# Layer 1's weights rounded from DRAM to DRAM behind the y transposes, and q of the next pair projected ahead of K

## The chip, the cores and the metric

One Trainium2 chip, all 8 of its cores. The program is the same on each; a core computes 16 blocks of 128 tokens of one of two sequences, and two more blocks on either side that it needs for the window of its neighbours. The metric is the device time of the slowest core, in microseconds. Nothing passes between cores.

## The reference

Two layers over x, (2, 8192, 1024) float32. Each layer is one conditioned mixer:

```python
def reference(x, c, w_ada, b_ada, norm_gain, w_in, q_gain, k_gain, sink, w_s, b_s, w_out):
    cond = jax.nn.silu(c)
    for l in range(2):
        shift, scale, gate = jnp.split(cond @ w_ada[l] + b_ada[l], 3, axis=-1)
        h = _rms(x) * norm_gain[l] * (1.0 + scale[:, None, :]) + shift[:, None, :]
        q, k, v, g_attn, u, v_gm, g_gm = jnp.split(h @ w_in[l], splits, axis=-1)
        # 8 query heads, 2 key heads, window of +-128 tokens, QK norm, ALiBi, a sink per head
        attn = _windowed_gqa(q, k, v, q_gain[l], k_gain[l], sink[l])
        gm = u * (w_s[l] applied to _rms(v_gm) in chunks of 128 tokens + b_s[l])
        y = concat([attn * silu(g_attn), gm * silu(g_gmlp)])
        x = x + gate[:, None, :] * (y @ w_out[l])
    return x
```

w_in is 1024 x 2816 per layer, w_out 1024 x 1024, both float32; the kernel multiplies in bf16.

## The kernel before

The blocks are worked in pairs, 17 of them: pairs 0 to 8 in layer 0, pairs 9 to 16 in layer 1. A pair's normed and transposed input stands in one of three buffers hT. `opening` does pairs 0 and 1, `step(g)` the middle, `last` the end. In step g TensorE works on three pairs at once (`at_step`): out of the pair before (`prev`), gates, u, v of the gMLP and attention of pair `a` = g, and q of the next pair `b` = g+1; k and v of the unit after (`kvs`) come in too. A step begins with the first score of pair a and is 31.5 us long where nothing is in the way. There is no scheduler: each engine's program is the written order of calls, and an engine waits at a semaphore where the call says so. The eight banks of PSUM are named at the call: bA is bank 0, bB bank 7, bC bank 1, bD bank 2; a bank is free when the engine that reads it has signalled (`drained`). The scores use banks 3 and 4, weigh banks 5 and 6.

The calls that matter here. `out(prev, i, hf, bank)` multiplies the transposed yT of block i by half hf of Wout, 8 matmuls, and needs both halves of yT; DVE takes the bank with two operations. `qp(b, i, bank)` projects q, 8 matmuls; ScalarE squares it, DVE sums, ScalarE scales, DVE writes qx. `k_proj` projects K, ScalarE squares it (ksq), and `k_norm` is a single matmul that sums the squares into the same bank; after that ScalarE and DVE write Kn and POOL copies it to Kz (`copy_k`), which the scores of the pair's second block read.

SP's queue issues, in the written order, every transpose by DMA (`q_turn` from qx to Qz, `y_turn` from y to yT, `turn` from xr to hT), the loads and the stores of x. A step's order on it: y_turn(prev,1,1), q_turn(a,1), y_turn(prev,1,0), store(prev,0), q_turn(b,0), y_turn(a,0,0), y_turn(a,0,1), store(prev,1), turn. What is issued there passes the DMA engines in that order.

POOL issues the loads that round float32 to bf16 on the way. Layer 0's weights lie in the buffer WA, and layer 1's sections overwrite them one after the other: kv and q go to a second buffer WB in step 7, once the last pieces of the adaLN weights (`load_ada1`, 12 pieces of 1 MB in steps 2 to 6, staged in WB and spare) are used up; gg, ga and vg at the start of step 8, u at its end, each over the section of layer 0 that was used last; Wout's halves in step 9 (`load_wout`). Each of these loads reads float32 rows of 2 KB (kv 1 KB) and writes half as many bytes.

## Time and profile before

| what | value |
|---|---|
| median of 3 runs | 641.76 us (638.57 to 644.57) |
| the profiled execution | 641.67 us |
| span of its slowest core, core 1 | 640.6 us |
| spans of the eight cores | 624.9 to 640.6 us |
| TensorE busy on core 1 | 572.9 us |
| bytes moved by DMA | 93.35 MB, mean 146 GB/s |

The profile is one execution, shown for its slowest core. TensorE's matmuls overlap, so a group of eight is given 1.89 us and the next starts 1.73 us after it. PEclk is the granted share of 2.4 GHz. A wait is idle time of an engine just before an instruction, with what released it.

### The profile page before, as it was taken

What the parts mean: (1) busy time and instruction counts of PE and PEld (TensorE: products, weight loads), DVE (VectorE), ACT (ScalarE), POOL (GpSimd) and SP (SyncE); (2) the same over time, 40 slices, a digit from 0 to 9 for tenths busy, and PEclk for the clock granted to TensorE, in tenths of its full rate; (3) what the DMA queues carried; (4) which work ended last, traced back from release to release, by engine and by line L of the source; (5) the groups of instructions that cost most, each with busy time, mean ns of one, the idle gap of its engine ahead of it and who ended that gap; (6) DMA issues with size and microseconds to landing.
All of it is one profiled execution on the core that took longest, in us unless ns stands there. A gap on an engine that the chain in (4) does not pass through costs nothing.

```text
span 640.6 us, 13724 instructions; the slowest of 8 cores (624.9 to 640.6 us)
## 1 busy us (share of the span) xinstructions
PE 572.9 (89%) x4343; PEld 317.0 (49%) x4343; DVE 370.9 (58%) x799; ACT 344.5 (54%) x698; POOL 126.1 (20%) x162
## 2 busy tenths in 40 slices
...
GB/s 146 207 200 204 172 169 196 61 191 187 224 75 161 172 188 130 140 118 214 189 161 199 137 196 109 186 101 174 59 190 42 190 42 187 46 165 35 116 42 108
DMA packets 122518, 93.35 MB, mean 146 GB/s; under 512 B 100176, under 2 KB 108752, under 8 KB 121424
## 3 DMA queue, kind: packets, MB, share of 16 engines
...
q14 instruction: 33, 0.27, 0.1%
...
## 4 chain that ended last, share of the span: by engine, by line
PE 72%; DMA 14%; DVE 4%; ACT 4%; issue 3%; SPq 1%; POOL 1%; DVEq 0%; ACTq 0%; POOLq 0%
PE ps L451 39%; PE ps L551 16%; DMA sb_WA<-w_q 7%; PE ps L520 5%; DMA sb_yT<-sb_y 4%; DMA sb_Qz<-sb_qx 3%; PE ps L539 3%; PE ps L422 3%; PE ps L439 2%; PE ps L481 1%; PE ps L477 1%; ACT sb_PT L852 1%; PE ps L430 1%; DVE sb_qx L1119 1%; PE ps L398 1%
## 5 line engine op out<-in xcount | busy, mean ns | idle before, releaser
L451 PE MATMUL ps<-sb_WA,sb_hT 128*128 128x512 bf16 x1232 | 291.2, 382 | 2.9 <-DVE sb_qx L1119 1.0
L451 PEld LDWEIGHTS ps<-sb_WA,sb_hT 128*128 128x128 bf16 x1232 | 117.6, 98 | 126.4 <-issue 10.9
L852 ACT ACTIVATE sb_PT<-ps 128x512 bf16<-128x512 f32 x204 | 118.0, 595 | 53.6 <-PE ps L520 51.2
L551 PE MATMUL ps<-sb_Wout,sb_yT 128*128 128x512 bf16 x544 | 129.3, 381 | 8.3 <-DMA sb_yT<-sb_y 6.2
L1487 POOL TENSOR_TENSOR sb_wgt<-sb_sg,sb_rinv 128x512 f32<-128x512 bf16 x34 | 36.1, 1061 | 398.7 <-DVE sb_rinv L1160 398.7
L520 PE MATMUL ps<-sb_Qz,sb_Kz 128*128 128x256 bf16 x408 | 75.6, 274 | 11.4 <-DMA sb_Qz<-sb_qx 6.4
L551 PEld LDWEIGHTS ps<-sb_Wout,sb_yT 128*128 128x128 bf16 x544 | 51.9, 98 | 63.5 <-issue 11.5
L1182 DVE TENSOR_TENSOR ps<-ps,sb_gate_bc 128x512 f32<-128x512 f32 x68 | 47.3, 695 | 51.5 <-PE ps L551 51.5
L1472 POOL COPY sb_Kz<-sb_Kn 64x1536 bf16<-64x1536 bf16 (+1 forms) x40 | 55.9, 1397 | 28.1 <-DVE sb_Kn L1060 24.2
L520 PEld LDWEIGHTS ps<-sb_Qz,sb_Kz 128*128 128x128 bf16 x408 | 34.3, 98 | 37.3 <-issue 13.4
L1185 DVE TENSOR_TENSOR sb_xres<-ps,sb_xres 128x512 f32<-128x512 f32 x68 | 47.1, 692 | 7.1
L1046 DVE TENSOR_SCALAR sb_hT<-sb_hT,sb_Gc,sb_adacol 128x256 bf16<-128x256 bf16 (+1 forms) x136 | 43.5, 398 | 8.4 <-DMA sb_hT<-sb_xr 7.9
L818 ACT ACTIVATE sb_vsq<-ps 128x512 bf16<-128x512 f32 x34 | 20.3, 596 | 47.0 <-PE ps L451 47.0
L762 ACT ACTIVATE sb_xr<-sb_xres 128x1024 bf16<-128x1024 f32 x35 | 36.8, 1059 | 11.0 <-DMA sb_xres<-xin 11.0
L1119 DVE TENSOR_TENSOR sb_qx<-ps,sb_ssq 128x512 bf16<-128x512 f32 x34 | 23.5, 691 | 29.3 <-ACT sb_ssq L844 29.3
L539 PEld LDWEIGHTS ps<-sb_Vaug,sb_PT 128*128 128x128 bf16 x816 | 34.3, 98 | 11.3 <-issue 0.9
L1024 DVE TENSOR_SCALAR sb_xr<-sb_xres,sb_msb 128x1024 bf16<-128x1024 f32 x35 | 24.8, 750 | 24.9 <-ACT sb_msb L774 24.9
L1089 DVE TENSOR_TENSOR sb_vn<-ps,sb_ssv 128x512 bf16<-128x512 f32 x34 | 23.5, 692 | 26.5 <-ACT sb_ssv L826 26.5
L539 PE MATMUL ps<-sb_Vaug,sb_PT 128*128 128x65 bf16 x816 | 36.5, 194 | 0.0
L834 ACT ACTIVATE sb_qsq<-ps 128x512 bf16<-128x512 f32 x34 | 20.3, 597 | 29.5 <-PE ps L451 29.5
L1106 DVE TENSOR_REDUCE sb_ssq<-sb_qsq 128x8 f32<-128x512 bf16 x34 | 23.3, 685 | 15.7 <-ACT sb_qsq L834 15.6
L408 PE MATMUL ps<-sb_mats,sb_xr 128*128 128x128 bf16 x56 | 5.8, 265 | 29.0 <-DVE sb_xr L1024 29.0
...
## 6 DMA issues: line engine op xcount, KB each, us to landing
...
```

Source lines behind the costliest of these rows:

```text
L451: m = nc.tensor.matmul(o[:], lhsT=H[:, kc, i * 128:(i + 1) * 128], rhs=W[:, kc, :], start=(kc == 0), stop=(kc == 7))
L520: m = nc.tensor.matmul(sc4[:, :, h * 64:(h + 1) * 64], lhsT=Kz[kv][:, 2 * r + h, kplace(n, j)], rhs=Qz[p.g % 2][:, kv * 4:(kv + 1) * 4, i ...
L539: m = nc.tensor.matmul(o[:, a * 65:(a + 1) * 65], lhsT=PT[kv * 3 + r][:, a * 128:(a + 1) * 128], rhs=Vaug[:, kslot(n, j), kv, 0:65], start ...
L551: m = nc.tensor.matmul(o[:], lhsT=yT[i][:, c, :], rhs=Wout[:, hf, c, :], start=(c == 4), stop=(c == 3))
L762: nc.scalar.activation(out=xr[i][:], in_=x[:], func=AF.Square, accum_out=ssb[k][:, i:i + 1]).then_inc(s_xsq, 1)
L852: nc.scalar.activation(out=PT[kv * 3 + r][:], in_=ps[3 + t % 2][:], func=AF.Exp).then_inc(s_pt, 1)
L1046: x = nc.vector.tensor_scalar(out=to, in0=to if n.u in by_dma else tb[:, c * 256 + i0 * 128:c * 256 + i1 * 128], scalar1=Gc[:, l, kc:kc + ...
L1119: nc.vector.tensor_tensor(out=to, in0=ps[bk].rearrange("p (k a e) -> p k a e", k=2, a=4), in1=bass.AP(tensor=w.tensor, offset=w.offset, ap ...
L1182: nc.vector.tensor_tensor(out=ps[bk][:], in0=ps[bk][:], in1=gate_bc[:, p.l, cols], op=ALU.mult).then_inc(s_om, 1)
L1185: nc.vector.tensor_tensor(out=xs, in0=ps[bk][:], in1=xs, op=ALU.add).then_inc(s_oa, 1)
L1472: nc.gpsimd.tensor_copy(out=Kz[kv][half, :, c:c + n.w], in_=bass.AP(tensor=v.tensor, offset=v.offset, ap=[list(v.ap[0]), [0, 6], list(v.ap ...
L1487: nc.gpsimd.tensor_tensor(out=wgt[:, i].rearrange("p (a e) -> p a e", e=64), in0=sg[p.g % 2][:, i].rearrange("p (a e) -> p a e", e=64), in ...
```

## The change

Four edits in one.

1. Layer 1's weights are loaded in two moves. POOL copies each section from DRAM to DRAM and rounds it on the way (`round_sec`, `round_wout`): rows of 4 KB float32 become rows of 2 KB bf16 in internal tensors. SP's queue then loads the rounded section to SBUF without a cast (`load_sec`, `load_wout` of SP's program), 8 KB for each partition (kv 4 KB). The host lays the float32 sections out for it.
2. The rounds are spread: kv and q in step 3, gg in 5, ga in 6, vg and u in 7, both halves of Wout in 8. The loads on SP's queue keep the waits that they had on POOL's.
3. In steps 2 to 8 POOL waits, ahead of its loads and rounds, until y_turn(prev, 1, 0) has landed. The wait of the adaLN pieces for ga(a, 1) is dropped.
4. In `step`, qp(b, 0) moves ahead of k_proj and takes bank 0; out(prev, 1, 0) moves from there to behind score(a, 1, 0, 0), ahead of k_norm, and takes bank 1. ScalarE's and DVE's orders follow.

```diff
@@ tensor program, step(g)
             up(a, 0, bD)
             weigh(a, 0, 0)
-            out(prev, 1, 0, bA)
+            qp(b, 0, bA)
             k_proj(kvs[0], bB)
             weigh(a, 0, 1)
             score(a, 1, 0, 0)
+            out(prev, 1, 0, bC)
             k_norm(kvs[0], bB)
-            qp(b, 0, bC)
             gmlp(a, 0, bD)
@@ scalar program, step(g)
+            q_square(b, 0, bA)
             k_square(kvs[0], bB)
+            q_scale(b, 0)
             prob(a, 1, 0, 0)
             k_scale(kvs[0], bB)
-            q_square(b, 0, bC)
             prob(a, 1, 0, 1)
-            q_scale(b, 0)
@@ vector program, step(g)
             denominator(a, 0, 0)
-            out(prev, 1, 0, bA)
+            q_reduce(b, 0)
             denominator(a, 0, 1)
             invert(a, 0)
+            q_norm(b, 0, bA)
             k_place(kvs[0], bB)
-            q_reduce(b, 0)
+            out(prev, 1, 0, bC)
             mixed(a, 0, bD)
-            q_norm(b, 0, bC)
             attend(a, 0)
@@ gpsimd program
+        def round_sec(k):
+            nc.gpsimd.dma_start(out=w1_bf[k], in_=w_in1[k].rearrange("j p c -> p j c")).then_inc(d_rw[k], 16)
+
+        def round_wout(h):
+            nc.gpsimd.dma_start(out=wo1_bf[h], in_=w_out1[h].rearrange("j p c -> p j c")).then_inc(d_rwo[h], 16)
...
             weight(prev, 1)
+            if g < 9:
+                po.wait_ge(*y_moved(prev, 1, 0))
             for pc in {2: (0, 1, 2, 3), 4: (4, 5, 6, 7), 5: (8, 9), 6: (10, 11)}.get(g, ()):
-                po.wait_ge(s_ga, 2 * a.g + 2)
                 load_ada1(pc)
-            if g == 7:
-                po.wait_ge(s_ada1, 12)
-                po.wait_ge(s_ga, 2 * a.g + 2)
-                load_sec(1, "kv")
-                load_sec(1, "q")
+            for k in {3: ("kv", "q"), 5: ("gg",), 6: ("ga",), 7: ("vg", "u")}.get(g, ()):
+                round_sec(k)
             if g == 8:
-                po.wait_ge(s_q, 18)
-                load_sec(1, "gg")
-                po.wait_ge(s_gg, 18)
-                load_sec(1, "ga")
-                po.wait_ge(s_ga, 18)
-                load_sec(1, "vg")
-            if g == 9:
-                load_wout(1, 0)
+                round_wout(0)
+                round_wout(1)
             weight(a, 0)
@@ sync program
+        def load_sec(k):
+            sy.wait_ge(d_rw[k], 16)
+            nc.sync.dma_start(out=woff[1, k], in_=w1_bf[k].rearrange("p j (m n) -> p (j m) n", n=SECS[k][1])).then_inc(d_w[1, k], 16)
+
+        def load_wout(h):
+            sy.wait_ge(s_out, 35 + h)
+            sy.wait_ge(d_rwo[h], 16)
+            nc.sync.dma_start(out=Wout[:, h], in_=wo1_bf[h].rearrange("p j (m n) -> p (j m) n", m=2)).then_inc(d_wo[1][h], 16)
...
             if g == 7:
                 turn(units[10])
+                sy.wait_ge(s_ada1, 12)
+                load_sec("kv")
+                load_sec("q")
+            if g == 8:
+                sy.wait_ge(s_q, 18)
+                load_sec("gg")
+                sy.wait_ge(s_gg, 18)
+                load_sec("ga")
+                sy.wait_ge(s_ga, 18)
+                load_sec("vg")
             store(prev, 0)
...
+            if g == 8:
+                sy.wait_ge(s_vg, 18)
+                load_sec("u")
+            if g == 9:
+                load_wout(0)
+                load_wout(1)
```

TensorE in a steady step of layer 1, from weigh(a, 0, 0) on. L551 (after: L555) is out, L422 (L426) k_proj, L539 (L543) weigh, L520 (L524) a score, L430 (L434) k_norm, L451 (L455) a projection, here of q from WB. Before:

```order
L539 MATMUL ps<-sb_Vaug,sb_PT 128x65 x12
L551 MATMUL ps<-sb_Wout,sb_yT 128x512 x8
L422 MATMUL ps<-sb_hT,sb_WB 128x256 x8
L539 MATMUL ps<-sb_Vaug,sb_PT 128x65 x12
L520 MATMUL ps<-sb_Qz,sb_Kz 128x4x64 x2
L430 MATMUL ps<-sb_ksq,sb_mats 128x256
L451 MATMUL ps<-sb_WB,sb_hT 128x512 x8
```

The same place of the changed kernel:

```order
L543 MATMUL ps<-sb_Vaug,sb_PT 128x65 x12
L455 MATMUL ps<-sb_WB,sb_hT 128x512 x8
L426 MATMUL ps<-sb_hT,sb_WB 128x256 x8
L543 MATMUL ps<-sb_Vaug,sb_PT 128x65 x12
L524 MATMUL ps<-sb_Qz,sb_Kz 128x4x64 x2
L555 MATMUL ps<-sb_Wout,sb_yT 128x512 x8
L434 MATMUL ps<-sb_ksq,sb_mats 128x256
```

q and out have changed places, and out now stands between k_proj and k_norm.

POOL in step 7, from weight(prev, 1) to weight(a, 0), before. L1487 (after: L1495) is weight, L1437 the load of a section:

```order
L1487 TENSOR_TENSOR sb_wgt<-sb_sg,sb_rinv 128x512 [waits s_rd,s_sg,s_ya,s_vo]
L1437 DMA sb_WB<-w_kv 128x8x256 [waits s_ada1,s_ga]
L1437 DMA sb_WB<-w_q 128x8x512
L1487 TENSOR_TENSOR sb_wgt<-sb_sg,sb_rinv 128x512 [waits s_rd,s_sg,s_ya,s_t]
L1472 COPY sb_Kz<-sb_Kn 64x6x256 [waits s_kn,s_sc,s_t]
```

The same place of the changed kernel, where L1447 is a round and d_ya1 is the semaphore of y's transpose:

```order
L1495 TENSOR_TENSOR sb_wgt<-sb_sg,sb_rinv 128x512 [waits s_rd,s_sg,s_ya,s_vo]
L1447 DMA bf_vg<-w_vg 512x1x1024 [waits d_ya1]
L1447 DMA bf_u<-w_u 512x1x1024
L1495 TENSOR_TENSOR sb_wgt<-sb_sg,sb_rinv 128x512 [waits s_rd,s_sg,s_ya,s_t]
L1480 COPY sb_Kz<-sb_Kn 64x6x256 [waits s_kn,s_sc,s_t]
```

Two loads to SBUF have become two rounds in DRAM, behind a wait for the transpose of y.

SP's queue in step 7, from y_turn(prev, 1, 0) on, before. L1615 (after: L1610) is y_turn, L1594 (L1589) turn of unit 10, L1584 (L1579) a store of x, L1603 (L1598) q_turn:

```order
L1615 DMA_TRANSPOSE sb_yT<-sb_y 128x4x128 [waits s_ya]
L1594 DMA_TRANSPOSE sb_hT<-sb_xr 128x8x128 [waits s_vv,s_vg,s_u,s_q,s_xr]
L1594 DMA_TRANSPOSE sb_hT<-sb_xr 128x8x128 [waits s_xr]
L1584 DMA x<-sb_xres_0 128x1024 [waits s_oa]
L1603 DMA_TRANSPOSE sb_Qz<-sb_qx 128x8x128 [waits s_qx,s_sc]
```

And of the changed kernel, with L1623 the load of a rounded section:

```order
L1610 DMA_TRANSPOSE sb_yT<-sb_y 128x4x128 [waits s_ya]
L1589 DMA_TRANSPOSE sb_hT<-sb_xr 128x8x128 [waits s_vv,s_vg,s_u,s_q,s_xr]
L1589 DMA_TRANSPOSE sb_hT<-sb_xr 128x8x128 [waits s_xr]
L1623 DMA sb_WB<-bf_kv 128x2048 [waits d_rwkv]
L1623 DMA sb_WB<-bf_q 128x4096 [waits d_rwq]
L1579 DMA x<-sb_xres_0 128x1024 [waits s_oa]
L1598 DMA_TRANSPOSE sb_Qz<-sb_qx 128x8x128 [waits s_qx,s_sc]
```

Two loads now stand ahead of the store and of q's transpose for the next step.

## Rows read from the trace of the kernel before

**Rows 1.** The page's head and its first part: engines, busy us (share of span), instructions.
```profile
span 640.6 us, 13724 instructions; the slowest of 8 cores (624.9 to 640.6 us)
PE 572.9 (89%) x4343; PEld 317.0 (49%) x4343; DVE 370.9 (58%) x799; ACT 344.5 (54%) x698; POOL 126.1 (20%) x162
```

**Rows 2.** The view of the cores: span and mean granted clock of core 0.
```profile
core 0: 624.9 us, clock 0.992
```

**Rows 3.** Timeline of TensorE, core 1: start, us, group, [idle before <- releaser].
```profile
159.65 0.38 PE L520 MATMUL ps<-sb_Qz,sb_Kz 128*128 128x256 bf16 x2 [0.67 <-DMA sb_Qz<-sb_qx]
...
311.98 1.02 PE L551 MATMUL ps<-sb_Wout,sb_yT 128*128 128x512 bf16 x4 [1.50 <-DMA sb_yT<-sb_y]
...
350.81 1.86 PE L551 MATMUL ps<-sb_Wout,sb_yT 128*128 128x512 bf16 x4 [4.73 <-DMA sb_yT<-sb_y]
...
407.65 0.58 PE L520 MATMUL ps<-sb_Qz,sb_Kz 128*128 128x256 bf16 x2 [5.75 <-DMA sb_Qz<-sb_qx]
```

**Rows 4.** Windows cut at steps 7, 8, 10, 11; columns in the first line.
```profile
core 1: us, PE busy (x) PEld busy (x) DVE busy (x) ACT busy (x) POOL busy (x), PEclk, DMA share, GB/s
293.40:328.00 34.60, 31.86 (x233) 16.87 (x228) 20.97 (x44) 21.49 (x45) 7.27 (x8) 1.00 0.98 195
328.00:369.80 41.80, 36.02 (x261) 19.88 (x261) 25.48 (x66) 20.92 (x44) 8.51 (x10) 0.94 0.99 171
407.70:441.30 33.60, 33.56 (x229) 17.96 (x230) 19.38 (x43) 19.07 (x39) 5.31 (x6) 0.93 0.70 137
441.30:472.80 31.50, 31.46 (x231) 17.10 (x228) 20.62 (x44) 19.38 (x40) 5.32 (x6) 1.00 0.52 123
```

**Rows 5.** The chain that ended last, from 325 to 355 us: start, us, what.
```profile
335.38 15.30 DMA sb_yT<-sb_y
```

**Rows 6.** The DMA view, issues: count, median us from issue to landing.
```profile
sb_yT<-sb_y SPq DMA_TRANSPOSE x62, 3.1
```

**Rows 7.** Timeline of POOL: DMA issues of ada1, of w_vg, of Wout's second half.
```profile
136.08 1.66 POOL L1453 DMA_DIRECT2D sb_WB<-ada  x3 [3.81 <-PE ps L451]
...
337.25 0.89 POOL L1437 DMA_DIRECT2D sb_WA<-w_vg  x1 [1.07 <-PE ps L451]
...
395.09 0.94 POOL L1442 DMA_DIRECT2D sb_Wout<-w_out  x1
```

**Rows 8.** DMA queues from 340 to 348 us: packets, MB, share of 16 engines.
```profile
q0 software_dynamic: 1088, 1.10, 91.2%
q1 hardware_dynamic: 1093, 0.27, 35.8%
```

**Rows 9.** DMA queues from 297 to 301 us, SP's queue alone.
```profile
q1 hardware_dynamic: 303, 1.11, 91.9%
```

**Rows 10.** Timeline of TensorE in a steady step (it opens at 472.66).
```profile
491.58 0.38 PE L520 MATMUL ps<-sb_Qz,sb_Kz 128*128 128x256 bf16 x2
...
492.00 0.27 PE L430 MATMUL ps<-sb_ksq,sb_mats 128*128 128x256 bf16 x1
...
492.12 1.89 PE L451 MATMUL ps<-sb_WB,sb_hT 128*128 128x512 bf16 x8
...
494.30 0.38 PE L520 MATMUL ps<-sb_Qz,sb_Kz 128*128 128x256 bf16 x2
...
494.51 1.89 PE L551 MATMUL ps<-sb_Wout,sb_yT 128*128 128x512 bf16 x8
...
497.27 1.89 PE L451 MATMUL ps<-sb_WA,sb_hT 128*128 128x512 bf16 x8
```

**Rows 11.** Timeline of ScalarE, ksq of the same step.
```profile
491.47 0.39 ACT L804 ACTIVATE sb_ksq<-ps 128x256 bf16<-128x256 f32 x1 [1.84 <-PE ps L422]
```

**Rows 12.** Timeline of DVE, the q norm of the same step.
```profile
496.43 0.69 DVE L1119 TENSOR_TENSOR sb_qx<-ps,sb_ssq 128x512 bf16<-128x512 f32 x1 [0.27 <-ACT sb_ssq L844]
```

**Rows 13.** Timeline of SP's DMA queue, q of pair 3 in step 2.
```profile
151.95 1.65 SPq L1603 DMA_TRANSPOSE sb_Qz<-sb_qx  x1
```

**Rows 14.** DMA queues from 354 to 359 us, POOL's queue alone.
```profile
q0 software_dynamic: 900, 0.92, 116.3%
```

More of the change, by code:

```diff
@@ L102, in build_program @@
     bada_gate_d = dram("bada_gate", [DEPTH, 1, D], F32, IN)
-    w_in = {(0, k): dram("w0_" + k, [128, 8, n], F32, IN) for k, (c, n) in SECS.items()}
-    w_in.update({(1, k): dram("w1_" + k, [8, 128, n], F32, IN).rearrange("k p n -> p k n") for k, (c, n) in SECS.items()})
+    w_in0 = {k: dram("w0_" + k, [128, 8, n], F32, IN) for k, (c, n) in SECS.items()}
+    w_in1 = {k: dram("w1_" + k, [n // 128, 128, 1024], F32, IN) for k, (c, n) in SECS.items()}
     wsT_d = dram("wsT", [DEPTH, 128, 8, 128], F32, IN)
@@ L107, in build_program @@
     hot_d = dram("hot", [128, 512], BF16, IN)
-    w_out = [dram("w_out0", [2, 128, 8, 512], F32, IN)]
-    w_out.append(dram("w_out1", [2, 8, 128, 512], F32, IN).rearrange("h k p n -> h p k n"))
+    w_out0 = dram("w_out0", [2, 128, 8, 512], F32, IN)
+    w_out1 = dram("w_out1", [2, 4, 128, 1024], F32, IN)
     e_d = dram("econst", [128, 1280], BF16, IN)
     x1_d = dram("x1", [NB * 128, D], F32, "Internal")
+    w1_bf = {k: dram("bf1_" + k, [128, n // 128, 1024], BF16, "Internal") for k, (c, n) in SECS.items()}
+    wo1_bf = [dram(f"bf1_out{h}", [128, 4, 1024], BF16, "Internal") for h in range(2)]
     out_d = dram("out", [OWN * 128, D], F32, "ExternalOutput")
@@ L208, in build_program @@
     d_w = {(l, k): sem(f"d_w{l}{k}") for l in range(DEPTH) for k in SECS}
+    d_rw = {k: sem("d_rw" + k) for k in SECS}
+    d_rwo = [sem(f"d_rwo{h}") for h in range(2)]
     d_wo = [[sem(f"d_wo{l}_{h}") for h in range(2)] for l in range(DEPTH)]
@@ L1434, in earlier @@
             done[signal] += 1
-        def load_sec(l, k):
-            nc.gpsimd.dma_start(out=woff[l, k], in_=w_in[l, k]).then_inc(d_w[l, k], 16)
-        def load_wout(l, h):
-            if l:
-                po.wait_ge(s_out, 35 + h)
-            nc.gpsimd.dma_start(out=Wout[:, h], in_=w_out[l][h]).then_inc(d_wo[l][h], 16)
+        def load_sec(k):
+            nc.gpsimd.dma_start(out=woff[0, k], in_=w_in0[k]).then_inc(d_w[0, k], 16)
+        def load_wout(h):
+            nc.gpsimd.dma_start(out=Wout[:, h], in_=w_out0[h]).then_inc(d_wo[0][h], 16)
+        def round_sec(k):
+            nc.gpsimd.dma_start(out=w1_bf[k], in_=w_in1[k].rearrange("j p c -> p j c")).then_inc(d_rw[k], 16)
+        def round_wout(h):
+            nc.gpsimd.dma_start(out=wo1_bf[h], in_=w_out1[h].rearrange("j p c -> p j c")).then_inc(d_rwo[h], 16)
         def load_x(n):
@@ L1517, in step @@
                 copy_k(n, 1)
-            if g == 8:
-                po.wait_ge(s_vg, 18)
-                load_sec(1, "u")
-            if g == 9:
-                load_wout(1, 1)
         def opening():
@@ L1624, in refill, with load_sec, load_wout @@
                 load_x(n, i)
+        def load_sec(k):
+            sy.wait_ge(d_rw[k], 16)
+            nc.sync.dma_start(out=woff[1, k], in_=w1_bf[k].rearrange("p j (m n) -> p (j m) n", n=SECS[k][1])).then_inc(d_w[1, k], 16)
+        def load_wout(h):
+            sy.wait_ge(s_out, 35 + h)
+            sy.wait_ge(d_rwo[h], 16)
+            nc.sync.dma_start(out=Wout[:, h], in_=wo1_bf[h].rearrange("p j (m n) -> p (j m) n", m=2)).then_inc(d_wo[1][h], 16)
         def opening():
```

13 lines of the change are left out of this document (3 added, 10 removed).

## Prediction

> **What bounds the kernel now.** I read the views in this order. The page gives TensorE busy for 89% of the 640.6 us span of core 1, the slowest [rows 1]; the execution was timed at 641.67 us, so 1.1 us lie outside the span, and it stands with the median of 641.76. The view of the cores shows that the same program takes 624.9 us on core 0 [rows 2]: 15.7 us of core 1's time are not work. The timeline of TensorE names its waits for transposes by DMA: 0.67 us for Qz at the start of step 3, 1.50 for yT in step 7, 4.73 for yT in step 8, 5.75 for Qz at the start of step 10, together 12.65 us [rows 3]. The windows, cut where a step's first score stands, compare the steps: step 10, after the longest wait, takes 33.6 us at a granted clock of 0.93, step 11, with nothing in the way, 31.5 us at 1.00 [rows 4], so 2.1 us are half clock (1.2 GHz for a part of the step). The four matmuls after the 4.73 us wait took 1.86 us where four took 1.02 us in step 7 [rows 3], 0.8 us more. Elsewhere TensorE runs gap to gap, and a step of 31.5 us is its own work.
>
> **Why the transposes are late.** The chain shows a y transpose issued at 335.38 that landed 15.30 us later; the DMA view's median for 62 of them is 3.1 us [rows 5, 6]. POOL had issued three weight loads by 337.25, 1 MiB as bf16 each (gg, ga, vg; the last is shown), and the step-10 wait comes after the second Wout half issued at 395.09 [rows 7]. The packet counts explain it: from 340 to 348 us POOL's queue moved 1088 packets and SP's 1093 [rows 8]. They take turns packet by packet, so a 256-byte packet of a transpose waits for a 1 KB packet of weights: 1093 in 8 us are 137 per us. With nothing of POOL's in flight SP's queue moved 1.11 MB in 4 us, 279 GB/s [rows 9].
>
> **The change part by part, against core 1's 640.6 us.**
>
> *Loads leave the path of the transposes.* No POOL transfer for layer 1 is in flight any more while y(prev,1), out's input, is transposed, because round_sec, round_wout and load_ada1 follow a wait on that very transpose, and step 9 has none at all. The waits in steps 7, 8 and 10 lose their cause: -1.50 -4.73 -5.75 = -11.98 us, and with them the half clock, -2.1 -0.8 = -2.9 us.
>
> *q ahead of K.* In a steady step the score at 491.58 is two matmuls, and such a pair takes 0.21 us until the next group (494.30 to 494.51), but k_norm starts 0.42 us after it [rows 10]. It waits for ScalarE's ksq, which runs 491.47 to 491.86 [rows 11]. Afterwards a whole out (eight matmuls, 1.73 us) stands between k_proj and k_norm, and the 0.2 us are gone: 14 steps (2 to 15) x 0.2 = -2.8 us. What could take it back is a bank. qx frees bank 0 for out(prev,1,1): its DVE write ended 3.3 us after qp's last matmul started to drain, 492.12+1.73 to 497.12 [rows 10, 12], and now out(prev,1,1) starts 4.0 us after qp (k_proj 0.87, weigh 0.37, score 0.22, out 1.73, k_norm 0.13, gmlp and score 0.66). Bank 1 is freed for vg(a,1) by out(prev,1,0): k_norm runs 1.4 us later than now, K's norm behind it ends about 22.8 us into the step, two DVE operations as long as that one (0.69 us) end at 24.3, and vg wants the bank at 24.3; today it waits the same way, 0.16 us, for qx (497.12 to 497.27 [rows 12, 10]). I take nothing for it and keep 0.3 us x 14 = 4 us as the bad bound. DVE and ScalarE have slack (58% and 54% busy [rows 1]), so the rest of their moved rows costs nothing; K's copies on POOL end later by what k_norm does, and the out, v_proj and vg (4.3 us of matmuls) still stand ahead of the score that reads them.
>
> *ada1 behind the y transpose.* In step 2, which opens at 127.4 by the spacing of the steps, POOL issued the four pieces from 136.08 [rows 7], 8.7 us in; y(1,1,0)'s transpose is issued 7.0 us in and lands 3.1 later [rows 6], so they start 1.5 us later and are done 1.5 us later. The q transpose issued at 151.95 [rows 13] already ended 0.67 us too late behind them. It is now issued some 3.5 us earlier, but turns with POOL's packets until these are through. Bounds: the old 0.67 us gone, or 0.67 + 1.5. I take 1.5 us, 0.83 more than now. Steps 4 to 6 had no such wait and I give them none.
>
> *Rounding and loading.* The rounds move what the old loads moved (7.75 MiB written as bf16, twice that read) and the SP loads are 7.75 MiB on top. No DRAM-to-DRAM transfer is in the trace. Its rate lies between the shared and the unshared weight load: 1.10 MB in 8 us at 91% is 151 GB/s, 0.92 MB in 5 us is 184 GB/s [rows 8, 14]; 2 MiB take 11.4 to 13.9 us. SP's loads I price with the 279 GB/s.
> Step 7: the rounds of vg and u can start about 17 us in, by my estimate: 2 MiB of x for unit 10 (7.5 us at 279 GB/s) stand ahead of y's transpose, which lands at 13, and some 4 us pass until POOL's packets flow. From there the engines have 11.4 to 13.9 us of rounds, 5.6 us of kv and q loads behind unit 10's transposes, 1.9 us of store and 0.9 us of q(8,0), all in one queue ahead of the score that opens step 8. Added up, 19.8 to 22.3 us; the two queues together ran at 127% of the engines' time [rows 8], so divided by 1.27, 15.6. q(8,0) lands between 33.6 and 40; wanted 32.9 us in (34.6 [rows 4] less the 1.50 and the 0.2). A wait of 0.7 to 7 us; I take 3.
> Step 8: from 15 us in, rounds of Wout 12.6, 2.0 MB of gg, ga, vg left 7.2, store and q 2.8: 22.6, or 17.8 shared; wanted 36 us in (41.8 [rows 4] less 4.73, 0.8 and 0.2). 0 to 2 us; I take 0.5.
> Step 10: Wout's halves, 7.5 us, are issued behind unit 13's transposes about 1.3 us into the step and the second lands near 11; out(9,0,1) wants it 10 us in. 0 to 3 us; I take 1.
>
> Sum: 640.6 - 11.98 - 2.9 - 2.8 + 0.83 + 3 + 0.5 + 1 = 628.25, and 1.1 outside the span: **629.3 us**, 1.9% less. The other slow cores lose the same waits; core 0 shows that a core with few of them ends at 624.9 before the 2.8 us, so none of them becomes the slowest by staying where it is.
> The Trainium skill, page DMA: Bandwidth & Descriptors, section Queues, rings and completion order, says that an engine goes round its queues and drains a whole packet before it switches. The trace agrees: 1088 against 1093. It speaks against 2 KB runs: a transpose packet beside a round waits for twice the bytes, with 64 packets an engine for a q transpose, 11 us instead of 7 while a round lasts. By that alone q(8,0), issued 22 us in with 4 us until it flows, would land 37.4 us in; the wait would be 4.5 us in place of my 3 and the sum 630.8.
>
> **The rivals.**
> (a) The forecast, chance 0.48: old waits gone, some 5 us returned where rounds and loads crowd. Its own range is 624 to 634.
> (b) Nothing returned, 0.20: the shared engines have room and q's earlier issue is enough. 640.6 - 12.65 - 2.9 - 2.8 + 1.1 = 623.4. For it: no wait in steps 4 to 6 though 1 to 2 MiB ran there. Against it: step 7's sum above.
> (c) The rounds pay for what they write to DRAM, 0.17. A load reads 4 bytes for each pair it keeps; a round reads 4 and writes 2 to the same memory. If that is the limit they take 1.5 times as long, 17 to 21 us for 2 MiB: step 8 opens 6 us later still, step 9 4 us, with 1 us of half clock each: 629.3 + 12 = 641, no change. For it: the unshared load already reads 2 x 184 = 368 GB/s [rows 14].
> The Trainium skill's HBM Reference, section Specifications (TRN2), gives about 358 GB/s per core; by it a round of 2 MiB, 6.3 MB through that memory, would take 17.6 us. The row's 368 is near it, and no run here shows a round.
> (d) The bank, 0.05: q's new place leaves DVE late and costs 0.3 us a step in place of the 0.2 gained: 629.3 + 2.8 + 4 = 636.
> (e) Slower, 0.10: a round runs at half the load's rate or less, 2 MiB in 25 us or more. Then it is still running when the next step's y(prev,1,0) is issued; that lands as late as now (15 us), POOL's wait behind it holds weight and copy_k, and every step from 4 to 9 ends with a q or y wait of the old size, 5 us and 1 of clock: 622.3 + 1.1 + 6 x 5 = 653. It decides once the returned waits exceed 18 us, and is slower by over 1% above 25. Against it: the trace has no transfer of this size below 137 GB/s.
>
> **How the numbers follow.** The likeliest is (a), 629.3. A range from 621.5 to 641 holds (a), (b), (d) and most of (c), about 0.86, and leaves out (e) and the tails. About 1% is what a measurement of this kernel tells from no change, so faster means under 635.3: (a), (b), half of (d) and a little of (c), 0.75; within 1% the rest of (c) and (d), 0.15; slower (e) and the tail of (c), 0.10.
>
> **What would show it.** Right: TensorE's waits for yT vanish in steps 7 and 8, no wait for Qz at the start of step 10; k_norm follows its predecessor without the 0.2 us and steady steps take 31.3 us; the wait that is left is for Qz at the start of steps 3 and 8; the packet counts of the two queues part from 1:1 in time, not in ratio. Wrong: a round of 1 MiB landing much later than 10 us after issue (c, e); a wait for a bank at vg or out(prev,1,1) (d); a wait for Wout of several us in step 10; POOL idle on d_ya beyond 20 us into a step (e).

## The result, and the profile after

The changed kernel takes 647.31 us (median of 14 runs, 644.11 at the least), the kernel before 641.52 beside it. The ratio is 1.008, 95% interval 1.0059 to 1.0102: 0.8% slower, where the prediction said 629.3 us and a range from 621.5 to 641. The profiled execution took 647.65 us, with core 7 the slowest. Some executions of every kernel here take up to 14% longer, with a lower granted clock on one die or both; each ratio compares only executions without that.

The page after, to be held against [rows 1], with the DMA queues (packets, MB, share of 16 engines):

```profile
span 646.6 us, 13736 instructions; the slowest of 8 cores (632.8 to 646.6 us)
...
PE 573.0 (89%) x4343; PEld 319.0 (49%) x4343; DVE 369.9 (57%) x799; ACT 342.9 (53%) x698; POOL 125.6 (19%) x162
...
q1 hardware_dynamic: 109808, 68.36, 45.9%
q0 software_dynamic: 9440, 31.98, 30.8%
```

TensorE has the same 573 us of work. The view of the cores shows that core 0, which had 624.9 us [rows 2], now has more waits too:

```profile
core 0: 632.8 us, clock 0.985
```

TensorE's timeline on core 7 has its waits at other places than that of core 1 in [rows 3]:

```profile
160.81 0.38 PE L524 MATMUL ps<-sb_Qz,sb_Kz 128*128 128x256 bf16 x2 [0.46 <-DMA sb_Qz<-sb_qx]
...
196.09 0.58 PE L524 MATMUL ps<-sb_Qz,sb_Kz 128*128 128x256 bf16 x2 [2.21 <-DMA sb_Qz<-sb_qx]
...
334.83 0.58 PE L524 MATMUL ps<-sb_Qz,sb_Kz 128*128 128x256 bf16 x2 [6.61 <-ACT sb_PT L856]
...
339.55 0.58 PE L524 MATMUL ps<-sb_Qz,sb_Kz 128*128 128x256 bf16 x2 [3.27 <-DMA sb_Qz<-sb_qx]
...
381.72 0.59 PE L524 MATMUL ps<-sb_Qz,sb_Kz 128*128 128x256 bf16 x2 [6.10 <-DMA sb_Qz<-sb_qx]
...
426.02 1.89 PE L555 MATMUL ps<-sb_Wout,sb_yT 128*128 128x512 bf16 x8 [0.45 <-DMA sb_Wout<-bf_out]
```

The waits for yT in steps 7 and 8 and for Qz at the opening of step 10 are gone, as forecast. In their place stand 2.21 us at the opening of step 4, 6.61 at the end of step 7, 3.27 at the opening of step 8 and 6.10 at that of step 9. The window between the two waits around 337 us ran at a granted clock of 0.50, 1.2 GHz (columns as in [rows 4]):

```profile
334.80:339.50 4.70, 1.44 (x11) 0.90 (x11) 2.01 (x3) 2.77 (x7) 0.00 (x0) 0.50 1.16 359
```

**What happens in step 7.** POOL waited for y's transpose and issued the rounds of vg and u; SP's queue issued unit 10's transposes 0.2 us later. First POOL's timeline, then that of SP's queue:

```profile
310.03 1.08 POOL L1447 DMA_DIRECT2D bf_vg<-w_vg  x1 [7.70 <-DMA sb_yT<-sb_y]
311.10 0.74 POOL L1447 DMA_DIRECT2D bf_u<-w_u  x1
```

```profile
310.27 3.65 SPq L1589 DMA_TRANSPOSE sb_hT<-sb_xr  x2
314.01 0.54 SPq L1623 DMA_DIRECT2D sb_WB<-bf_kv  x1
314.64 3.60 SPq L1623 DMA_DIRECT2D sb_WB<-bf_q  x1
318.33 2.29 SPq L1579 DMA_DIRECT2D x<-sb_xres  x1
320.78 13.76 SPq L1598 DMA_TRANSPOSE sb_Qz<-sb_qx  x1
334.69 1.22 SPq L1610 DMA_TRANSPOSE sb_yT<-sb_y  x1
```

The DMA view from 316 to 328 us:

```profile
q0 software_dynamic: 662, 1.32, 94.8%
q1 hardware_dynamic: 563, 0.14, 8.8%
```

POOL's queue alone keeps the engines busy for 94.8% of the time, with rounds that move 1.32 MB in 12 us, 110 GB/s as written, where the shared cast load moved 137 and the unshared one 184 ([rows 8, 14]). The transposes get about one packet of theirs for each packet of a round: 47 per us, where they got 137 in [rows 8]. Two transposes of unit 10 are 2048 packets of 256 bytes. Behind them ScalarE stands still, since it must not overwrite xr:

```profile
332.95 1.06 ACT L766 ACTIVATE sb_xr<-sb_xres 128x1024 bf16<-128x1024 f32 x1 [6.76 <-DMA sb_hT<-sb_xr]
```

The probabilities are next in ScalarE's program, and TensorE waits 6.61 us for them. Behind the transposes in the same queue stand the kv and q loads, the store and q of pair 8: another 3.27 us. The two waits add up to 9.88 us on core 7, and to 6.54 to 10.83 on the eight cores.

### The profile page after: what moved, and what is told of

It reads as the page before. It is cut to its first block, busy times and chain, and to the rows that moved or that the text cites. A ratio compares the mean times of both kernels' runs of the same rounds, so it can differ in the third digit from the quotient of the medians.

```text
span 646.6 us, 13736 instructions; the slowest of 8 cores (632.8 to 646.6 us)
## 1 busy us (share of the span) xinstructions
PE 573.0 (89%) x4343; PEld 319.0 (49%) x4343; DVE 369.9 (57%) x799; ACT 342.9 (53%) x698; POOL 125.6 (19%) x162
## 2 busy tenths in 40 slices
DMA packets 119318, 101.22 MB, mean 157 GB/s; under 512 B 100304, under 2 KB 100688, under 8 KB 117328
## 4 chain that ended last, share of the span: by engine, by line
PE 64%; DMA 19%; DVE 4%; SPq 4%; ACT 4%; issue 3%; POOL 1%; DVEq 0%; ACTq 0%; POOLq 0%
PE ps L455 37%; PE ps L555 13%; DMA sb_Qz<-sb_qx 10%; DMA sb_WA<-w_q 7%; PE ps L524 5%; PE ps L543 3%; PE ps L426 2%; SPq L1589 2%; DMA sb_Wout<-bf_out 1%; PE ps L443 1%; DVE ps L1186 1%; DMA sb_spare<-x 1%; SPq L1610 1%; DVE sb_xres L1189 1%; SPq L1623 1%
## 5 line engine op out<-in xcount | busy, mean ns | idle before, releaser
L455 PE MATMUL ps<-sb_WA,sb_hT 128*128 128x512 bf16 x1232 | 294.6, 385 | 4.2 <-DMA sb_WA<-w_q 1.1
L455 PEld LDWEIGHTS ps<-sb_WA,sb_hT 128*128 128x128 bf16 x1232 | 118.8, 99 | 130.0 <-issue 17.5
L555 PE MATMUL ps<-sb_Wout,sb_yT 128*128 128x512 bf16 x544 | 128.0, 379 | 2.5 <-DVE sb_Vaug L1072 1.0
L1495 POOL TENSOR_TENSOR sb_wgt<-sb_sg,sb_rinv 128x512 f32<-128x512 bf16 x34 | 36.4, 1071 | 350.3 <-DVE sb_rinv L1164 350.3
L524 PE MATMUL ps<-sb_Qz,sb_Kz 128*128 128x256 bf16 x408 | 76.3, 276 | 22.7 <-DMA sb_Qz<-sb_qx 12.0
L555 PEld LDWEIGHTS ps<-sb_Wout,sb_yT 128*128 128x128 bf16 x544 | 52.8, 98 | 57.2 <-issue 4.0
L524 PEld LDWEIGHTS ps<-sb_Qz,sb_Kz 128*128 128x128 bf16 x408 | 34.4, 98 | 48.8 <-issue 24.8
L543 PEld LDWEIGHTS ps<-sb_Vaug,sb_PT 128*128 128x128 bf16 x816 | 33.9, 97 | 11.1 <-issue 0.6
L543 PE MATMUL ps<-sb_Vaug,sb_PT 128*128 128x65 bf16 x816 | 36.1, 193 | 0.0
## 6 DMA issues: line engine op xcount, KB each, us to landing
sb_WB<-ada POOLq DMA_DIRECT2D x12, 512.0 KB, 11.4
```

Source lines behind the costliest of these rows:

```text
L455: m = nc.tensor.matmul(o[:], lhsT=H[:, kc, i * 128:(i + 1) * 128], rhs=W[:, kc, :], start=(kc == 0), stop=(kc == 7))
L524: m = nc.tensor.matmul(sc4[:, :, h * 64:(h + 1) * 64], lhsT=Kz[kv][:, 2 * r + h, kplace(n, j)], rhs=Qz[p.g % 2][:, kv * 4:(kv + 1) * 4, i ...
L543: m = nc.tensor.matmul(o[:, a * 65:(a + 1) * 65], lhsT=PT[kv * 3 + r][:, a * 128:(a + 1) * 128], rhs=Vaug[:, kslot(n, j), kv, 0:65], start ...
L555: m = nc.tensor.matmul(o[:], lhsT=yT[i][:, c, :], rhs=Wout[:, hf, c, :], start=(c == 4), stop=(c == 3))
L1495: nc.gpsimd.tensor_tensor(out=wgt[:, i].rearrange("p (a e) -> p a e", e=64), in0=sg[p.g % 2][:, i].rearrange("p (a e) -> p a e", e=64), in ...
```

## The experiments

Ratios are to the kernel before, run beside it on the same chip, with the 95% interval in brackets; the changed kernel itself stands at 1.008. Not all experiments ran on the same chip, so a difference of two ratios is known to about half a per cent, by their intervals.

**1. Edit 4 alone.**

```diff
-            out(prev, 1, 0, bA)
+            qp(b, 0, bA)
             k_proj(kvs[0], bB)
             weigh(a, 0, 1)
             score(a, 1, 0, 0)
+            out(prev, 1, 0, bC)
             k_norm(kvs[0], bB)
-            qp(b, 0, bC)
```

> The kernel before with edit 4 alone: q of the next pair ahead of K, the third output behind the score; the loads stay as before. Theory 1 (the place of q is neutral for TensorE and only gives the q transposes some 3.5 us more time): steady steps stay at 31.3 to 31.6 us, the waits for yT in steps 7 and 8 stay (1.5 and 4.7 us), the waits for Qz at the start of steps 3 and 10 shrink by up to 3.5 us each; 641.5 - 0.7 - 3.5 = 637 us. Theory 2 (the place of q saves 0.2 us in each of 14 steps, as the prediction had it): 634 us. Theory 3 (the new place costs time, and is what made the changed kernel slower): 645 us or more.

Measured: 639.46 us, ratio 0.991 (0.988 to 0.9943). The order of q wins 0.9% by itself, and it hides the y transposes too, which neither theory nor prediction had said: step 8's out(7, 1, 0) comes later, so y(7, 1, 0), issued at 333.36 us on core 2, is 0.27 us late and not 2.45 as on that core before (4.73 on core 1, [rows 3]):

```profile
346.22 1.03 PE L551 MATMUL ps<-sb_Wout,sb_yT 128*128 128x512 bf16 x4
347.52 1.02 PE L551 MATMUL ps<-sb_Wout,sb_yT 128*128 128x512 bf16 x4 [0.27 <-DMA sb_yT<-sb_y]
```

Seven cores wait for it 0.57 us at most, core 7 still 2.29. What stays are waits in steps 9 and 10, for q (3.69 and 2.15 us on core 2) and for u (up to 3.51, on core 6).

**2. Edits 1 to 3 without edit 4.** The hunk above, reversed in the changed kernel.

> Edits 1 to 3 without edit 4: the rounds and the loads on SP's queue, with q in its old place. Theory 1 (the transposes of steps 7 and 8 go packet for packet with the rounds, and q's earlier place wins some slack): ScalarE's wait for hT and TensorE's 6.6 us behind it in step 7 stay, the waits for Qz at the start of steps 4, 8 and 9 are as long or up to 3.5 us longer: 648 to 655 us. Theory 3 (edit 4 made it slower): 640 us or less, and no 6.6 us wait in step 7.

Measured: ratio 1.0126 (1.0093 to 1.016). On core 2 the wait behind ScalarE is 8.19 us, those for Qz at steps 8 and 9 are 3.78 and 6.87; on the same core of the changed kernel they are 8.12, 2.62 and 5.02. The cost lies in edits 1 to 3; edit 4 softens it.

**3. The rounds of step 7 behind unit 10's transposes.**

```diff
+            if g == 7:
+                po.wait_ge(*turned(units[10]))
             for k in {3: ("kv", "q"), 5: ("gg",), 6: ("ga",), 7: ("vg", "u")}.get(g, ()):
                 round_sec(k)
```

> The changed kernel, but in step 7 POOL waits until the transposes of unit 10 have landed before it issues the rounds of vg and u. Theory 1 (the rounds' packets alternate one for one with unit 10's 2048 transpose packets, and ScalarE, which normalises unit 11 only after that, holds the probabilities): the transposes land within 5 us of issue instead of about 20, TensorE's 6.6 us wait for ScalarE at the end of step 7 is gone with about 1 us of half clock; the opening of step 8 still waits for Qz, 3 to 6 us; 639 to 644 us. Theory 2 (the DMA engines have too much to do in step 7, whatever the order): the same time is lost a little later, at the opening of step 8, 9 us or more; 646 to 649 us.

Measured: ratio 1.0111 (1.005 to 1.0172). ScalarE's wait is gone, and q's has grown from 2.62 to 10.55 us (core 2), where the two together were 10.74:

```profile
340.91 0.58 PE L524 MATMUL ps<-sb_Qz,sb_Kz 128*128 128x256 bf16 x2 [10.55 <-DMA sb_Qz<-sb_qx]
```

The other cores wait 11.9 to 13.2 us there. Theory 1 was too narrow: which transposes meet the rounds only decides who waits. The engines have more to do in this stretch than it holds.

**4. The rounds spread out.**

```diff
-            for k in {3: ("kv", "q"), 5: ("gg",), 6: ("ga",), 7: ("vg", "u")}.get(g, ()):
+            for k in {3: ("ga",), 5: ("vg",), 6: ("u",)}.get(g, ()):
                 round_sec(k)
-            if g == 8:
-                round_wout(0)
-                round_wout(1)
+            if g in (7, 8):
+                round_wout(g - 7)
...
+        for k in ("kv", "q", "gg"):
+            round_sec(k)
         opening()
```

> The changed kernel with the rounds placed elsewhere, the same bytes: kv, q and gg at the end of the opening, where the DMA engines stand idle for 12 us, ga in step 3, vg in 5, u in 6, and one half of Wout each in steps 7 and 8. Theory 1 (the loss comes from 2 MiB of rounds beside transposes in steps 3, 7 and 8): the waits for Qz at the start of steps 4, 8 and 9 and ScalarE's in step 7 fall from 18 us together to 6 or less; 630 to 637 us. Theory 2 (the added DRAM traffic as a whole is too much, and what is saved in one step is lost in another): new waits in steps 4 to 7; 643 us or more.

Its runs gave no interval (the two fastest took 645.83 and 645.98 us, beside 644.67); the profile tells more. On core 0 step 7's wait behind ScalarE is 2.23 us and steps 8 and 9 open with 1.61 and none, but 2.5 MiB of rounds in the opening last into step 2, and step 3 opens with a wait of 3.92 us for q:

```profile
142.40 1.01 PE L555 MATMUL ps<-sb_Wout,sb_yT 128*128 128x512 bf16 x2 [6.57 <-DMA sb_yT<-sb_y]
```

This run also shows a round with hardly anything beside it on its own core, from 122 to 134 us:

```profile
q0 software_dynamic: 652, 1.30, 92.7%
q1 hardware_dynamic: 232, 0.06, 3.7%
```

1.30 MB in 12 us, as in step 7: it isn't the core's own transposes that make the round slow. But all eight cores have rounds in flight in this stretch, and each moves 1.24 to 1.31 MB. The changed kernel shows what fewer of them do. Each core's times count from its own first instruction, so cores can be compared only roughly. The rounds of step 7 flow from 303 to 307 us on for cores 0, 3, 5 and 6 and from 309 to 314 for cores 1, 2, 4 and 7. First core 5 from 308 to 312 us, while cores 1, 4 and 7 move at most 0.09 MB:

```profile
q0 software_dynamic: 381, 0.75, 98.6%
```

Core 7 from 316 to 320 us, with rounds on all eight cores:

```profile
q0 software_dynamic: 168, 0.34, 94.5%
```

And core 7 from 324 to 328 us, when cores 0, 3, 5 and 6 have none left:

```profile
q0 software_dynamic: 273, 0.54, 93.5%
```

The engines are about as busy in all three, and the bytes in 4 us go from 0.34 to 0.75 MB. With all eight cores rounding, a core moves half to two thirds of what it moves when about half of them do. No run made one core round alone, so this is read from the traces and not tried.

**5 and 6. Rounds cut, loads cut.** The edit below is the first; the second cuts the loads on SP's queue to 16 partitions in the same way. Both compute layer 1 with wrong weights.

```diff
-            nc.gpsimd.dma_start(out=w1_bf[k], in_=w_in1[k].rearrange("j p c -> p j c")).then_inc(d_rw[k], 16)
+            nc.gpsimd.dma_start(out=w1_bf[k][0:16], in_=w_in1[k].rearrange("j p c -> p j c")[0:16]).then_inc(d_rw[k], 16)
```

> The changed kernel with every round cut to its first 16 of 128 rows, at its old place; the loads on SP's queue keep their size (8 KB for each partition) and read overlapping stretches of those rows, so layer 1 computes with wrong weights. Theory 1 (what costs is that the rounds run beside the transposes, longer than priced): all the waits for Qz at the openings of steps 4, 8 and 9 and ScalarE's wait for hT in step 7 go, with their half clock, 18 + 5 us less than the changed kernel: 622 to 628 us, ratio to before 0.97 to 0.98. Theory 2 (the loads in the transposes' own queue are what costs): waits of 3 to 6 us at the openings of steps 8 and 9 stay, 636 us or more.

Measured: ratio 0.980 (0.9751 to 0.9848). No wait of step 4, 7, 8 or 9 is left above 1.5 us on core 7. What stays are 2.50 us at the opening of step 3 and 2.43 for Wout.

> The changed kernel with full rounds, but each load on SP's queue cut to 16 of 128 partitions, so layer 1 computes with wrong weights. Theory 1 (the rounds cost): the 6.6 us wait behind ScalarE in step 7 stays as it is; the Qz waits at the openings of steps 8 and 9 shrink by what 1.5 and 3 MB take (up to 5 us each), since the engines have less to do: 638 to 643 us. Theory 2 (the loads cost): every large wait gone, 628 us or less.

Measured: ratio 0.9955 (0.9926 to 0.9983). The wait behind ScalarE is still there (5.67 us, core 7), and none stands at the openings of steps 8 and 9; 2.92 us are left at that of step 4. Against 1.008, the rounds are worth 2.8% and the loads 1.25%, each known to about half a per cent: both theories hold a part, the rounds the larger.

**7. A copy in the round's place.**

```diff
-            nc.gpsimd.dma_start(out=w1_bf[k], in_=w_in1[k].rearrange("j p c -> p j c")).then_inc(d_rw[k], 16)
+            nc.gpsimd.dma_start(out=w1_bf[k], in_=bass.AP(tensor=e_d.tensor, offset=e_d.offset, ap=[[1280, 128], [0, SECS[k][1] // 128], [1, 1024]])).then_inc(d_rw[k], 16)
```

> The changed kernel with each round replaced by a copy from DRAM to DRAM without a cast: the same 2 KB runs written, but only 2 KB read for each instead of 4 KB, from a small table, so layer 1 computes with wrong weights. Theory A (rival c of the prediction: the bytes read and written in DRAM set the rate; the rounds went at 0.44 MB in 4 us at a busy share of 0.96, where a cast load alone went at 0.92 MB in 5 us): a third less or better, 0.66 MB or more in 4 us, the step 7 wait falls from 6.6 to 2 us or less, 634 to 640 us. Theory B (each 2 KB packet has a cost of its own, whatever it reads): packets and waits unchanged, 645 to 649 us.

Measured: ratio 0.9895 (0.9858 to 0.9931). From 312 to 324 us on core 2:

```profile
q0 software_dynamic: 490, 1.93, 92.0%
q1 hardware_dynamic: 345, 0.08, 3.7%
```

1.93 MB in 12 us and not 1.32, in packets of 4 KB. The packet had changed with the bytes, and the source is a small table that is read again and again, so two more runs were made on this.

**8. Rounds in runs of 1 KB.** The host lays the sections out as before.

```diff
-    w_in1 = {k: dram("w1_" + k, [n // 128, 128, 1024], F32, IN) for k, (c, n) in SECS.items()}
+    w_in1 = {k: dram("w1_" + k, [8, 128, n], F32, IN) for k, (c, n) in SECS.items()}
...
-            nc.gpsimd.dma_start(out=w1_bf[k], in_=w_in1[k].rearrange("j p c -> p j c")).then_inc(d_rw[k], 16)
+            nc.gpsimd.dma_start(out=w1_bf[k].rearrange("p j (m n) -> p (j m) n", n=SECS[k][1]), in_=w_in1[k].rearrange("k p n -> p k n")).then_inc(d_rw[k], 16)
```

> The changed kernel with the float32 sections in the old layout, rows of 2 KB, so that a round writes runs of 1 KB (kv 512 B) instead of 2 KB; bytes, places and waits as in the changed kernel. Theory A (the bytes in DRAM set a round's rate, about 0.44 MB in 4 us in step 7, whatever the run): about 430 packets in 4 us, so the transposes that alternate with them pass twice as fast, unit 10's land in about 10 us and not in 20, ScalarE's 6.6 us wait in step 7 falls under 2 us; the Qz wait at the opening of step 8 stays or grows a little; 640 to 645 us, ratio to before 0.995 to 1.003. Theory B (each packet has its own cost): 220 packets in 4 us as now, the rounds last twice as long, 660 us or more.

Measured: ratio 1.0124 (1.0082 to 1.0166). Core 3 from 312 to 324 us, then TensorE's two waits:

```profile
q0 software_dynamic: 1313, 1.33, 92.3%
q1 hardware_dynamic: 1094, 0.27, 21.2%
```

```profile
329.55 0.55 PE L524 MATMUL ps<-sb_Qz,sb_Kz 128*128 128x256 bf16 x2 [3.08 <-ACT sb_PT L856]
...
338.91 0.58 PE L524 MATMUL ps<-sb_Qz,sb_Kz 128*128 128x256 bf16 x2 [7.96 <-DMA sb_Qz<-sb_qx]
```

Twice the packets, the same bytes: 1.33 against 1.32 MB on core 7 of the changed kernel. The transposes pass nearly twice as fast (1094 against 563 packets). ScalarE's wait shrinks and q's grows: from 5.12 and 3.20 us to 3.08 and 7.96 on core 3, and in the mean of the eight cores from 5.3 and 3.6 to 4.2 and 5.4. The run length shifts the loss from one wait to the other and does not make it smaller.

**9. A copy of the weights without a cast**, to a scratch tensor, beside a round of 16 rows of 128.

```diff
+            nc.gpsimd.dma_start(out=w1_cp[k], in_=w_in1[k].rearrange("j p c -> p j c")[:, :, 0:512]).then_inc(d_rw[k], 16)
```

> The changed kernel with each round replaced by a round of its first 16 of 128 rows and a copy of the whole without a cast: 2 KB of float32 read for each 2 KB written, from the weights themselves to a scratch tensor of the same size as the rounded one; layer 1 computes with wrong weights. The packets of step 7 are compared with the round's 0.44 to 0.55 MB in 4 us and with the 0.93 MB in 4 us of the copies from a small table in 4 KB packets. Theory A (the bytes that pass DRAM, 6 per element for a round, 4 here): 0.66 to 0.83 MB in 4 us. Theory B (the write to DRAM alone sets it): 0.44 to 0.55 MB. Theory C (the cast is what is slow): 0.9 MB or more.

Measured: ratio 1.000 (0.9952 to 1.0048). Core 1 from 312 to 324 us:

```profile
q0 software_dynamic: 528, 1.90, 94.6%
q1 hardware_dynamic: 425, 0.10, 4.3%
```

0.63 MB in 4 us, just under theory A's figure. Counted as what passes DRAM, a round's 1.32 MB written are 3.96 MB read and written, the two copies' 1.90 and 1.93 are 3.80 and 3.86: 330, 317 and 322 GB/s over 12 us. That they lie within 4% of each other is in part luck of the core and the stretch. Over the whole of step 7's rounds or copies and all eight cores (the microseconds in which POOL's queue moves 0.04 MB or more), the means are 378 GB/s for the rounds, 324 for those in 1 KB, 390 for the copies from the table and some 340 here, and single cores range from 273 to 597. As bytes written alone the same means are 126, 108, 195 and 162 GB/s. So theories B and C fail: neither the bytes written alone nor the cast sets the rate, and run 8 excludes the number of packets. The bytes read and written in DRAM come closest to one price, within a fifth in the means, and run 4 shows that the other cores' traffic moves it.

**10. Part of edit 3 with edit 4**, the loads as before.

```diff
+            if g < 9:
+                po.wait_ge(*y_moved(prev, 1, 0))
             for pc in {2: (0, 1, 2, 3), 4: (4, 5, 6, 7), 5: (8, 9), 6: (10, 11)}.get(g, ()):
-                po.wait_ge(s_ga, 2 * a.g + 2)
                 load_ada1(pc)
```

> The kernel before with edit 4 and the part of edit 3 that does not need the rounds: before the adaLN pieces of steps 2 to 6 POOL waits for y(prev, 1, 0) to have landed, not for ga(a, 1); the weight loads stay as in the kernel before. Theory 1: the wait only moves these issues by a microsecond or two; the same as edit 4 alone, ratio 0.988 to 0.994 to before. Rival (POOL's weigh factors and K copies stand behind a late y in steps 7 and 8, where the loads crowd the queue): 642 to 648 us.

Measured: ratio 1.0009 (0.9976 to 1.0041): 1% worse than edit 4 alone, the rival's figure. On core 4 q(3, 0) is 2.30 us late, and the wait for u in step 9 is 4.62 us:

```profile
162.73 0.38 PE L520 MATMUL ps<-sb_Qz,sb_Kz 128*128 128x256 bf16 x2 [2.30 <-DMA sb_Qz<-sb_qx]
```

**11. The old wait in step 2 alone.**

```diff
-            if g < 9:
+            if g == 2:
+                po.wait_ge(s_ga, 2 * a.g + 2)
+            elif g < 9:
                 po.wait_ge(*y_moved(prev, 1, 0))
```

> The changed kernel, but in step 2 alone POOL waits for ga(a, 1) as before, and not for y(prev, 1, 0), ahead of its four adaLN pieces. Theory 1 (edit 3 makes these pieces start later and keep q(3,0) back; edit 4 with edit 3 measured 0.010 slower than edit 4 alone): the Qz wait at the opening of step 3 goes, up to 2.5 us, with 1.5 us of half clock, 2 to 4 us less than the changed kernel, ratio 1.002 to 1.005. Rival (edit 3's 0.010 came from steps 7 to 10): ratio 1.008 as the changed kernel.

Measured: ratio 1.0109 (1.0075 to 1.0143). The wait at the opening of step 3 is gone from core 6, the slow core of this run, but 4.20 us stand at that of step 5 and the waits of steps 7 to 9 are of the old size (6.37, 3.09 and 3.62). No gain: theory 1 fails here. How edit 3's 1% in run 10 divides between steps 2 and 7 to 9 stays open.

**12 and 13. Rounds only where there is room.** u in step 3, Wout's halves in 5 and 6; kv, q, gg, ga and vg loaded with a cast by POOL in steps 7 and 8 with their old waits; the old wait in step 2.

```diff
-            for k in {3: ("kv", "q"), 5: ("gg",), 6: ("ga",), 7: ("vg", "u")}.get(g, ()):
-                round_sec(k)
+            for k in {3: ("u",), 5: (0,), 6: (1,)}.get(g, ()):
+                round_wout(k) if isinstance(k, int) else round_sec(k)
```

> Edit 4, edit 3 in steps 3 to 6 only, and rounds for three pieces only, in the steps with room: u in step 3, Wout's halves in steps 5 and 6; SP's queue loads these; kv, q, gg, ga and vg stay rounding loads on POOL's queue in steps 7 and 8 with their old waits. By theory 1 (a round costs only where it meets the transposes of steps 7 and 8; edit 4 alone lost 10 us in step 9 and 4 in step 10, where u and Wout were late): no wait in steps 3 to 7, the opening of step 9 still waits for Qz by 2 to 4 us, the waits for u and Wout go: 633 to 637 us, ratio 0.982 to 0.988. Rival (the rounds cost what they win): 0.991 or more.

Measured: 630.17 us, ratio 0.9864 (0.9833 to 0.9895). Faster than both kernels. No core waits for u in step 9 any more, and from 345 to 450 us no core waits for a DMA longer than 1.96 us. But edit 4 alone had 0.991, and the two intervals overlap: that the three rounds win something of their own is likely by these waits and not shown by the times.

> As the kernel with three pieces rounded, and vg as well: vg and u in step 3, Wout's halves in 5 and 6. POOL's queue then carries gg and ga alone in step 8. Theory 1: the Qz wait at the opening of step 9 falls under 1 us, and 2 MiB of rounds in step 3 delay q(4,0) by 2 to 4 us, since 1.5 MiB did by up to 2.2 in the changed kernel: 633 to 638 us, ratio 0.982 to 0.989. Rival (step 3 has no room for 2 MiB): a wait of 6 us or more at the opening of step 4, 641 us or more.

Inconclusive: its runs went from 633.06 to 689.2 us and give no interval. The two fastest, 633.06 and 633.58 us beside 639.09, look no better than three pieces.

**14. The same, with one call moved in DVE's program.**

```diff
             q_norm(b, 0, bA)
-            k_place(kvs[0], bB)
             out(prev, 1, 0, bC)
+            k_place(kvs[0], bB)
```

> The kernel with three pieces rounded, and one call moved in DVE's program: it takes out(prev, 1, 0) from bank 1 ahead of K's norm, not behind it. Theory 1 (the 0.2 us that k_norm lost per step are lost again at vg(a, 1), which waits 0.34 us for DVE's xres in bank 1, because DVE stands at K's norm for ScalarE's tk): that wait goes, steady steps fall from 31.3 to 31.6 us to about 31.1 to 31.3, 14 steps by 0.25 is 3.5 us: ratio to before 0.979 to 0.984. Rival (K's norm, now 1.4 us later, makes its copies late for the scores of the next pair, or the gap appears at another place): steady steps as now, 0.986 or more.

Measured: 626.94 us, ratio 0.9769 (0.9708 to 0.9829), the best version. Unlike k_norm's own term, this one shows in every step. TensorE and DVE in a steady step of the changed kernel (core 7):

```profile
529.57 0.38 PE L524 MATMUL ps<-sb_Qz,sb_Kz 128*128 128x256 bf16 x2
529.79 1.89 PE L555 MATMUL ps<-sb_Wout,sb_yT 128*128 128x512 bf16 x8
531.51 0.27 PE L434 MATMUL ps<-sb_ksq,sb_mats 128*128 128x256 bf16 x1
...
534.02 1.06 PE L443 MATMUL ps<-sb_WB,sb_hT 128*128 128x128 bf16 x16
535.12 1.89 PE L455 MATMUL ps<-sb_WA,sb_hT 128*128 128x512 bf16 x8
```

```profile
533.09 0.48 DVE L1064 SCALAR_TENSOR_TENSOR sb_Kn<-ps,sb_kgq,sb_tk 128x256 bf16<-128x256 f32 x1 [1.49 <-ACT sb_tk L816]
533.49 0.69 DVE L1186 TENSOR_TENSOR ps<-ps,sb_gate_bc 128x512 f32<-128x512 f32 x1
534.29 0.69 DVE L1189 TENSOR_TENSOR sb_xres<-ps,sb_xres 128x512 f32<-128x512 f32 x1
```

The 0.2 us ahead of k_norm are gone (529.57, 529.79, 531.51 back to back), but vg(a, 1) at 535.12 waits for bank 1 until DVE's second operation on it is done, and that stands behind Kn, for which DVE waited 1.49 us. With the call moved (core 2):

```profile
512.61 0.69 DVE L1190 TENSOR_TENSOR sb_xres<-ps,sb_xres 128x512 f32<-128x512 f32 x1
513.21 0.47 DVE L1065 SCALAR_TENSOR_TENSOR sb_Kn<-ps,sb_kgq,sb_tk 128x256 bf16<-128x256 f32 x1
```

```profile
514.03 1.06 PE L444 MATMUL ps<-sb_WB,sb_hT 128*128 128x128 bf16 x16
514.93 1.89 PE L456 MATMUL ps<-sb_WA,sb_hT 128*128 128x512 bf16 x7
```

From v_proj to vg 0.90 us and not 1.10. Steps 11 to 15, from a step's last gmlp to the next one's, add up to 157.71 us before, 157.55 after the change, and 155.94 here. With edit 4 alone and with the three pieces rounded they are 157.6 as well, on every core, so the place of q is neutral for TensorE, as theory 1 of run 1 had it, and the moved call is what takes off 0.3 us in each step.

## Why the prediction was wrong, step by step

**The old waits (-11.98).** Right: all three are gone. But edit 4 alone takes much of it: it moves out(prev, 1, 0) back and gives y slack, and this term credited it with none.

**Step 7's sum, priced at 3 us, is the step that failed.** It measured 6.61 + 3.27 = 9.88. Two things were wrong in it. The rate: 2 MiB of rounds were given 11.4 to 13.9 us, from cast loads; at the 110 GB/s measured on core 7 they need 19, and on the eight cores they flowed for 14 to 19 us. This is rival (c), the cost of writing to DRAM, priced at 17 to 21 us and given a chance of 0.17; the copies show that the bytes read and written count, and the traces that the other cores' rounds slow them. And its list of who waits: I priced q(8, 0) alone, taking unit 10's transposes as done before the rounds flowed. They were issued within a quarter of a microsecond of each other, and ScalarE, which waits for hT ahead of the probabilities, passed that on to TensorE. The sum also has two slips: 17 us and its own 15.6 to 22.3 us put q(8,0) at 32.6 to 39.3 and not at 33.6 to 40, and layer 1's weights are 7.5 MiB in bf16, not 7.75 (the profile moved 7.87 MB more, 101.22 against 93.35). Neither changes the argument.

**Step 8's sum, 0.5 us**, measured 6.10 at the opening of step 9. The transpose of q(9,0), issued at 361.95 us, landed 19.63 us later. Ahead of it in its queue were the loads of gg, ga and vg and the store; after them it went packet for packet with the rounds of Wout. Either cut of runs 5 and 6 removes the wait.

**Step 3.** 1.5 us were allowed, 0.83 above the old wait; 0.46 were measured there, and 2.21 at the opening of step 4, where the kv and q rounds keep q(4, 0) back. The term had only looked at adaLN's pieces.

**Step 10's Wout, 1 us**: 0.45. Right in kind.

**k_norm, -2.8 us**: nothing. The mechanism was named as rival (d), bank 1 wanted by vg(a, 1) at the moment it comes free; I took nothing for it and it took back nearly all of the gain (0.03 us a step are left). My own estimate had DVE done with the bank 24.3 us into the step and vg wanting it at 24.3: no margin, and so a price, not a zero.

**The half clock (-2.9)** came back at other places, as behind the 6.61 us wait. The span came out 18.35 us above the sum: 6.88 from step 7, 5.60 from step 8, 1.17 from step 3, -0.55 from Wout and 2.8 from k_norm make 15.90; the other 2.45 are taken to be half clock and small waits, and were not measured apart.

**The pages cited.** The Trainium skill, DMA: Bandwidth & Descriptors, section Queues, rings and completion order, has an engine drain a whole packet before it switches queues. The trace agrees: 1094 transpose packets passed beside 1 KB packets, 563 beside 2 KB, and 345 beside 4 KB. But the 4.5 us worked out from it for the opening of step 8 missed as well: 3.27 stood there and 6.61 ahead of it, and 1 KB runs do not make the kernel faster. The section Specifications (TRN2) of the skill's HBM Reference gives about 358 GB/s for a core; the 330 of the rounds on core 7 in step 7 lie 8% under it, the mean of the eight cores, 378, 6% above. The estimate of 17.6 us for 2 MiB that the prediction worked out from it was a better price than mine.
